# Key stage of a sparse-attention decoder layer: token tiles loaded in two layouts, without transposing DMAs

**Trace summary.** One profiled execution on the slowest core, in us unless ns is written; L12 is line 12 of the kernel. 1 busy time (PEld: TensorE's weight loads), 2 busy tenths in 40 slices (PEclk: granted clock), 3 DMA queues, 4 the chain that ended last, 5 costly groups with the idle time before them and its releaser, 6 DMA issues. The chain is left out here.

```text
span 2723.4 us, 46366 instructions; the slowest of 8 cores (2708.9 to 2723.4 us)
## 1 busy us (share of the span) xinstructions
PE 2393.8 (88%) x13416; PEld 1096.4 (40%) x13416; DVE 1196.5 (44%) x2651; ACT 1742.5 (64%) x2572; POOL 530.3 (19%) x441
## 2 busy tenths in 40 slices
PE   2588888887956899999999999999988779999999
PEld 1254444444422334344443444444333335444444
DVE  4444555554754413131331322333334446776676
ACT  0465666665435799999999999899888614111111
POOL 0112444342022000324232132130000011121110
PEclk8698888888978899999999999999999889999999
DMA  8999999993622101121201111110004053122203
GB/s 229 207 203 198 212 210 210 196 213 94 169 73 53 30 1 28 49 49 47 52 26 45 36 34 40 38 52 3 20 20 119 8 155 88 47 71 54 58 5 124
DMA packets 284421, 242.91 MB, mean 89 GB/s; under 512 B 208546, under 2 KB 241842, under 8 KB 283860
## 3 DMA queue, kind: packets, MB, share of 16 engines
q1 hardware_dynamic: 264660, 195.63, 30.0%
q0 software_dynamic: 19520, 44.31, 7.1%
HBM read 189.34 MB, written 25.45 MB: 79 GB/s over the span
## 5 line engine op out<-in xcount | busy, mean ns | idle before, releaser
L1915 ACT ACTIVATE PT<-bk 128x1024 bf16<-128x1024 f32 x1168 | 1138.7, 1024 | 157.9 <-PE bk L1769 97.7
L1769 PE MATMUL bk<-MQ,KTx 128*128 128x512 bf16 x2176 | 656.2, 382 | 24.8 <-DVE MQ L2066 15.6
L1788 PE MATMUL bk<-PT,Vreg 128*128 128x512 bf16 x2176 | 643.6, 379 | 11.0 <-DVE osb L2001 9.6
L588 PE MATMUL bk<-Wkv,xT 128*128 128x512 bf16 (+1 forms) x1024 | 239.4, 386 | 98.1 <-DMA xT<-xn 81.4
L1788 PEld LDWEIGHTS bk<-PT,Vreg 128*128 128x128 bf16 x2176 | 208.3, 97 | 283.1 <-issue 43.5
L2291 ACT ACTIVATE rst<-bk 128x512 f32<-128x512 f32 x128 | 76.5, 597 | 349.7 <-PE bk L2240 319.8
L1769 PEld LDWEIGHTS bk<-MQ,KTx 128*128 128x128 bf16 x2176 | 165.4, 98 | 254.4 <-issue 202.5
L2017 DVE TENSOR_SCALAR rsc<-bk 128x1 f32<-128x1 f32 x128 | 20.0, 156 | 498.7 <-PE bk L1811 487.6
L2255 PE MATMUL bk<-W2b,hid 128*128 128x512 bf16 x1024 | 222.3, 379 | 0.0
L698 ACT ACTIVATE xjunk<-Woutb 128x1024 bf16<-128x1024 f32 x128 | 135.5, 1059 | 104.6 <-DMA Woutb<-xr 90.2
L2369 DVE TENSOR_TENSOR KTx<-bk,KTx 128x512 f32<-128x512 f32 x256 | 175.8, 691 | 40.4 <-DVE KTx L2369 31.3
(11 more groups left out here) (242 smaller groups left out, 2860.7 us busy)
## 6 DMA issues: line engine op xcount, KB each, us to landing
Woutb<-xr SPq DMA_DIRECT2D x128, 512.0 KB, 5.4
wld<-w_ada POOLq DMA_DIRECT2D x64, 256.0 KB, 3.1
Vreg<-w_ff SPq DMA_DIRECT2D x32, 512.0 KB, 3.3
KTx<-xr SPq DMA_DIRECT2D x16, 512.0 KB, 5.6
out<-KTx SPq DMA_DIRECT2D x16, 512.0 KB, 2.7
KTx<-w_ada SPq DMA_DIRECT2D x2, 2048.0 KB, 22.0
xt_scr<-xT SPq DMA_DIRECT2D x16, 256.0 KB, 5.7
KTx<-w_in POOLq DMA_DIRECT2D x16, 256.0 KB, 6.8
```

Source lines behind the costliest of these rows:

```text
L588: e.matmul(o, lhsT=xT[q % 2][:, k, c0:c0 + 128], rhs=m.Wkv[:, k, 256:256 + n], start=(k == 0), stop=False)
L1769: mm = e.matmul(o, lhsT=lk, rhs=MQ[p][g][:, s_ // 16, :], start=True, stop=(mk is None))
L1788: mm = e.matmul(OB[g], lhsT=lv, rhs=PT[n % NPT][:, g * 512:(g + 1) * 512], start=(idx == 0), stop=(idx == nb - 1))
L1915: e.activation(out=PT[n % NPT][:], in_=SC[n % 2][:], func=AF.Exp).then_inc(a_e, 1)
```

**Starting point.**

| what | value |
|---|---|
| time, median of 3 runs | 2739.76 us |
| lowest and highest run | 2730.7, 2845.03 us |
| span of the profiled execution (slowest core) | 2723.4 us |
| spans of the 8 cores | 2708.9 to 2723.4 us |
| PE, DVE, ACT, POOL busy over the span | 88%, 44%, 64%, 19% |
| first and last matmul of L588 (tile projection) | 82.4 and 650.1 us |

**Task.**

```python
def rms_norm(x, g):
    xf = x.astype(jnp.float32)
    y = xf * lax.rsqrt(jnp.mean(xf * xf, axis=-1, keepdims=True) + EPS)
    return (y * g.astype(jnp.float32)).astype(x.dtype)

# x (1, 16384, 1024) f32
h = rms_norm(x, norm1_g[l]) * (1.0 + sc1) + sh1
...
proj = h @ w_in                       # 1024 x 1816
u, q, kc, vc, ksl, vsl, kw, vw, g = jnp.split(proj, splits, axis=-1)
k_cmp = rms_norm(compress_blocks(kv4(kc), *cmp_k), kc_gain)   # block MLP, 32 tokens, stride 16
v_cmp = compress_blocks(kv4(vc), *cmp_v)
k_sel = rms_norm(kv4(ksl), ks_gain)
k_win = rms_norm(kv4(kw), kw_gain)
...
attn_out = nsa_attention(q, k_cmp, v_cmp, k_sel, kv4(vsl), k_win, kv4(vw), gates)
x = x + ga1 * (jnp.concatenate([pool_out, attn_out], axis=-1) @ w_out)
h = rms_norm(x, norm2_g[l]) * (1.0 + sc2) + sh2
x = x + ga2 * (jnp.square(jax.nn.relu(h @ w_ff1[l])) @ w_ff2[l])
```

**Patch.** The host passes the token tiles a second time as `xf`, feature-major: for each tile 128 partitions of 8 x 128 f32. The key stage loads each tile in both layouts, 512 KB each, into three slots of each kind. ScalarE squares the token-major copy in place for the sums; the root of the tile's sum is now taken by the same instruction as the roots of the key norms of an earlier tile, and so is VectorE's reciprocal. TensorE transposes the reciprocal, broadcast along the free axis, in f32 with the identity, which leaves in a PSUM bank 128 x 128 values with the reciprocal of token t in column t on every partition. VectorE multiplies the feature-major tile by this bank and writes `xT` in bf16, one tile ahead of the projection. The transposing DMAs, `xn` and the scaling by a scalar are gone. The key transposes use banks 0 and 1 throughout, bank 7 holds the spread reciprocals, and the compression MLP's small outputs move to banks 2 and 3.

```diff
@@ -163,6 +163,7 @@
         return nc.dram_tensor(name, list(shape), dt, kind="ExternalInput").ap()
 
     m.xr = din("xr", [S, D])
+    m.xf = din("xf", [NT, 128, 1024])
     m.ccol_d = din("ccol", [128, 8])
     m.wada = din("w_ada", [D, 6 * D])
     m.bada = din("b_ada", [1, 6 * D])
@@ -238,7 +239,10 @@
                 m.W1c = [sb("W1c%d" % kv, [128, 32, 256], BF16, st) for kv in range(2)]
                 m.W2c = sb("W2c", [128, 2, 2, 64], BF16, st)
                 m.posT = sb("posT", [64, 2, 32], BF16, st)
-                m.d_x = [sem("kv_d_x%d" % j) for j in range(4)]
+                m.d_x, m.d_xf = [sem("kv_d_x%d" % j) for j in range(3)], [sem("kv_d_xf%d" % j) for j in range(3)]
+                m.xe = sb("xe", [128, 2 * D], F32, st)
+                slots = [m.early[:, j * D:(j + 1) * D] for j in range(4)] + [m.xe[:, j * D:(j + 1) * D] for j in range(2)]
+                m.xs, m.xfs = slots[0:3], slots[3:6]
                 m.d_w1 = sem("kv_d_w1")
                 m.wst = [m.big[64 * h:64 * h + 64, (1 - h) * 8192 + 4096:(2 - h) * 8192] for h in range(2)]
                 m.wbf = [m.KT[1 - h][64 * h:64 * h + 64, 0:8192] for h in range(2)]
...
@@ -339,8 +343,9 @@
                 e.dma_start(out=badm[:], in_=m.badam_d[:, :]).then_inc(d_const, 16)
         e.wait_ge(p_mod, 1)
         e.wait_ge(d_wst[3], 16)
-        for s in range(4):
-            e.dma_start(out=m.early[:, s * D:(s + 1) * D], in_=m.xr[s * 128:(s + 1) * 128, :]).then_inc(m.d_x[s], 16)
+        for s in range(3):
+            e.dma_start(out=m.xs[s], in_=m.xr[s * 128:(s + 1) * 128, :]).then_inc(m.d_x[s], 16)
+            e.dma_start(out=m.xfs[s], in_=m.xf[s, :, :]).then_inc(m.d_xf[s], 16)
 
     def pool(e):
         e.memset(ones[:], 1.0).then_inc(g_set, 1)
...
@@ -446,12 +451,10 @@
 
 
     cols, banks, ident, identb = m.cols, m.banks, m.ident, m.identb
-    NX, NG = 4, NT // 4
-    xs = [m.early[:, j * D:(j + 1) * D] for j in range(NX)]
-    xn = [sb("xn%d" % j, [128, D], BF16, st) for j in range(3)]
+    NX, NG = 3, NT // 4
+    xs, xfs = m.xs, [x.rearrange("p (k t) -> p k t", k=8) for x in m.xfs]
     xT = [sb("xT%d" % j, [128, 8, 512], BF16, st) for j in range(2)]
-    xst = sb("xst", [128, 4, 3], F32, st)
-    kst = [sb("kst%d" % j, [128, 3, 4], F32, st) for j in range(2)]
+    kst = [sb("kst%d" % j, [128, 3, 5], F32, st) for j in range(2)]
     sq = sb("sq", [128, 2, 128], F32, st)
     kn = [sb("kn%d" % j, [128, 2, 128], F32, st) for j in range(3)]
     kwst = [sb("kwst%d" % j, [128, 128 + 384 * j], BF16, st) for j in range(2)]
@@ -460,22 +463,20 @@
     B2c = sb("B2c", [128, 128], F32, st)
     cT = [[sb("cT%d_%d" % (kv, b), [128, 16, 129], BF16, st) for b in range(2)] for kv in range(2)]
     spill = sb("spill", [128, 2, 16], BF16, st)
-    xjunk = sb("xjunk", [128, 1024], BF16, st)
     hidT = sb("hidT", [128, 8, 128], BF16, st)
     ctok = sb("ctok", [128, 2, 2, 64], F32, st)
     ckn = sb("ckn", [128, 2, 64], F32, st)
     cst = sb("cst", [128, 3, 2], F32, st)
-    d_x, d_sv = m.d_x, [sem("kv_d_sv0"), sem("kv_d_sv1")]
+    d_x, d_xf, d_sv = m.d_x, m.d_xf, [sem("kv_d_sv0"), sem("kv_d_sv1")]
     d_kw, d_vw = [sem("kv_d_kw0"), sem("kv_d_kw1")], [sem("kv_d_vw0"), sem("kv_d_vw1")]
     d_w1, d_ov = m.d_w1, sem("kv_d_ov")
 
-    a_xs, a_xr, v_xr, v_xn = sem("kv_a_xs"), sem("kv_a_xr"), sem("kv_v_xr"), sem("kv_v_xn")
...
@@ -519,20 +520,21 @@
     STEPS = NT + 6
 
 
-    def by_pe(s):
-
-        return s % 8 in ()
-
-    def n_pe(s):
-
-        return sum(1 for u in range(s + 1) if by_pe(u))
-
-    def turned(e, s):
-
-        if by_pe(s):
-            e.wait_ge(v_tt, n_pe(s))
-        else:
-            e.wait_ge(d_t[s % 3], 16 * sum(1 for u in range(s % 3, s + 1, 3) if not by_pe(u)))
+    def has_x(s):
+
+        return 0 <= s + XA < NT
+
+    def has_k(s):
+
+        return 0 <= s - 1 < NT
+
+    def stat_cols(s):
+
+        return slice(0 if has_x(s) else 1, 1 + ((4 if window(s - 1) else 2) if has_k(s) else 0))
+
+    def n_rt(s):
+
+        return s + XA + 1
...
@@ -541,15 +543,9 @@
             e.wait_ge(p_p, 4 * (q - 1))
             e.wait_ge(d_sv[q % 2], 16 * (q // 2))
 
-    def sp_turn(e, s):
-        q, c0 = s // 4, (s % 4) * 128
-        e.wait_ge(v_xn, s + 1)
-        turn_free(e, q)
-        e.dma_start_transpose(out=xT[q % 2][:, :, c0:c0 + 128], in_=xn[s % 3][:]).then_inc(d_t[s % 3], 16)
-
     def sp_save(e, s):
         q = s // 4
-        turned(e, s)
+        e.wait_ge(v_xt, s + 1)
         if s % 8 == 0:
             e.dma_start(out=m.xt_scr[s // 8, :, :].rearrange("p (k t) -> p k t", k=8),
                         in_=xT[q % 2][:, :, (s % 4) * 128:(s % 4 + 1) * 128]).then_inc(d_sv[q % 2], 16)
@@ -558,20 +554,21 @@
             e.dma_start(out=m.hx_scr[i // 4, :, :, i % 4, :], in_=xT[q % 2][:, :, 480:512]).then_inc(d_sv[q % 2], 16)
 
     def sp(e):
-        for s in range(NT + 6):
-            if 0 <= s - NX < NT and not by_pe(s - NX):
-                sp_turn(e, s - NX)
-            if NX <= s < NT:
-                e.wait_ge(v_xn, s - NX + 1)
+        for s in range(NX, NT + 7):
+            if s < NT:
+                e.wait_ge(a_xs, s - NX + 1)
                 e.dma_start(out=xs[s % NX], in_=m.xr[s * 128:(s + 1) * 128, :]).then_inc(d_x[s % NX], 16)
+            if NX <= s - 3 < NT:
+                e.wait_ge(v_xt, s - 3 - NX + 1)
+                e.dma_start(out=m.xfs[s % NX], in_=m.xf[s - 3, :, :]).then_inc(d_xf[s % NX], 16)
             if s == 4:
                 e.dma_start(out=B2c[:], in_=m.b2_d[:, :].broadcast_to([128, 128])).then_inc(d_ov, 16)
                 e.wait_ge(g_one, 5)
                 for g in range(2):
                     e.dma_start(out=m.VO7[:, g, 66:322], in_=m.ov7_d[:, :]).then_inc(d_ov, 16)
                     e.dma_start(out=m.VOn[:, :, g, 66:132], in_=m.ovw_d[:, :, :]).then_inc(d_ov, 16)
-            if s >= 6 and s % 8 in (5, 6):
-                sp_save(e, s - 6)
+            if s >= 7 and s % 8 in (6, 7):
+                sp_save(e, s - 7)
         e.wait_ge(d_ov, 80)
         for j in range(2):
             e.wait_ge(d_sv[j], 16 * (NG // 2))
...
@@ -588,40 +585,33 @@
             e.matmul(o, lhsT=xT[q % 2][:, k, c0:c0 + 128], rhs=m.Wkv[:, k, 256:256 + n], start=(k == 0), stop=False)
         e.matmul(o, lhsT=m.onesb[0:33, :], rhs=m.brow2[0:33, 0:n], start=False, stop=True).then_inc(p_p, 1)
 
+    def pe_r(e, s):
+
+        e.wait_ge(v_rr, s + 1)
+        if s >= 1:
+            e.wait_ge(v_xt, s)
+        e.transpose(out=rbank, in_=kst[(s + 1) % 2][:, 2, 0:1].broadcast_to([128, 128]), identity=ident[:]).then_inc(p_r, 1)
+
     def pe_kt(e, s):
         q, c0 = s // 4, (s % 4) * 128
         e.wait_ge(v_kn, s + 1)
...
         if s % 4 == 0 and q >= 1:
-            e.wait_ge(v_kt, 2 * (q - 1) + 1)
+            e.wait_ge(v_kt, 2 * q)
             e.wait_ge(a_kt, q)
-        if s % 8 == 4 and n_pe(s + 3):
-            e.wait_ge(v_tt, n_pe(s + 3))
-        if s % 8 == 0 and cmp_done(2, s + 2):
-            e.wait_ge(v_c, CSTEPS * (cmp_done(2, s + 2) - 1) + 2)
-        if s % 8 == 0 and cmp_done(4, s + 2):
-            e.wait_ge(a_kc, cmp_done(4, s + 2))
-        bs, bw = kt_banks(q)
-        mm = e.transpose(out=bs[:, c0:c0 + 128], in_=kn[s % 3][:, 0, :], identity=ident[:])
+        mm = e.transpose(out=banks[0][:, c0:c0 + 128], in_=kn[s % 3][:, 0, :], identity=ident[:])
         if window(s):
-            mm = e.transpose(out=bw[:, c0:c0 + 128], in_=kn[s % 3][:, 1, :], identity=ident[:])
+            mm = e.transpose(out=banks[1][:, c0:c0 + 128], in_=kn[s % 3][:, 1, :], identity=ident[:])
...
-
-        e.wait_ge(v_xn, s + 1)
-        if s >= 8:
-            e.wait_ge(v_kt, 2 * (2 * (s // 8) - 1) + 2)
-        if n_pe(s) > 1:
-            e.wait_ge(v_tt, n_pe(s) - 1)
-        for k in range(8):
-            mm = e.transpose(out=tbank[:, k, :], in_=xn[s % 3][:, k * 128:(k + 1) * 128], identity=identb[:])
-        mm.then_inc(p_tt, 1)
 
     def pe_c(e, q):
         if q >= 1:
             e.wait_ge(a_c, q)
             e.wait_ge(v_cc, q)
         for h in range(2):
+            if h == 0 and cmp_done(4, 4 * q + 4):
+                e.wait_ge(a_kc, cmp_done(4, 4 * q + 4))
+            if h == 1 and cmp_done(2, 4 * q + 4):
+                e.wait_ge(v_c, CSTEPS * (cmp_done(2, 4 * q + 4) - 1) + 2)
             for k in range(8):
...
@@ -695,9 +683,17 @@
 
     def act_x(e, s):
         e.wait_ge(d_x[s % NX], 16 * (s // NX + 1))
-        e.activation(out=xjunk[:], in_=xs[s % NX], func=AF.Square, accum_out=xst[:, s % 4, 0:1]).then_inc(a_xs, 1)
-        e.wait_ge(a_xs, s + 1)
-        e.activation(out=xst[:, s % 4, 1:2], in_=xst[:, s % 4, 0:1], func=AF.Sqrt, scale=1.0 / D, bias=m.epsc[:, 0:1]).then_inc(a_xr, 1)
+        e.activation(out=xs[s % NX], in_=xs[s % NX], func=AF.Square, scale=0.25, accum_out=kst[(s + 1) % 2][:, 0, 0:1]).then_inc(a_xs, 1)
+
+    def act_rt(e, s):
+        t, c = kst[(s + 1) % 2], stat_cols(s)
+        if has_x(s):
+            e.wait_ge(a_xs, s + XA + 1)
```

(126 more changed lines are left out.)

1 line of the change is left out of this document (removed).

**Forecast.** The prediction took DMA engines to bound the key stage, their need per tile hardly moving at 4.0 to 4.2 us; a shorter path saving about 0.15 us a tile, 20 us in all, gave 2720 us, between 2672 and 2768 us.

**Outcome.** The edit cost 2.9% of the run time.

| | before | after |
|---|---|---|
| time, median (us) | 2736.55 | 2853.6 |
| lowest run (us) | 2730.7 | 2809.02 |
| span of the profiled run (us) | 2723.4 | 2812.3 |
| first and last L585 / L588 matmul (us) | 82.4, 650.1 | 83.4, 733.9 |

The ratio of after to before is 1.0286 (95% interval 1.0259 to 1.0314): slower by some 78 us (0.0286 of 2730). The median of after is so far above its lowest run because two of its four runs were disturbed by a lower clock on one die; the ratio leaves such runs out. The key stage alone is longer by 83 us, from 568 to 651 us between its first and last projection; what follows took 2073 us before and 2078 us after.

What follows compares the result with a forecast made beforehand.

Steps and rivals of the forecast that it cites:

- the DMA engines set the pace, and that their need of a tile stays at 4.0 to 4.2 us: Key stage: DMA stays the limit; removing transposing DMAs (1.65 us) and adding a 512 KB load (1.66 us) hardly moves it.
- the packets of the saves: Key stage DMA: saves of keys, values and xT make roughly 0.3 of the packets under 512 B, transposes the rest.
- one transpose of 0.35 us more on TensorE, 4.0 us a tile, still below DMA: Key stage, TensorE: one added 128x128 f32 transpose raises some 3.7 us a tile to about 4.0, still below DMA.
- waits for transposing DMAs turn into waits for the second load: Key stage, TensorE ahead of L588: 19.5 us of waits in 200 us become waits for the second load.
- a shorter path saves 0.15 us a tile, 20 us in all: Key stage: the shorter path between load and product takes about 0.15 us off each tile, 20 us in all.
- The room on VectorE and ScalarE: Key stage: VectorE has room at under 2.8 us a tile; ScalarE loses one small root.
- The product was put at 1.1 to 1.4 us: Key stage, VectorE: a product with a PSUM operand, 1.1 to 1.4 us by estimate, replaces an 866 ns scaling.
- The forecast's strongest way to the other side: Key stage loads run nearer 270 GB/s than 316; a tile costs 4.65 us of DMA, kernel 2775 us; slower by over 2%: 0.12.

**Why the prediction was wrong.**

**The main cause.** The kernel became slower, 1.0286 times the time before (1.0259 to 1.0314), because the new spreading transpose on TensorE and the product on VectorE wait for each other once a tile. There is one PSUM bank for the spread reciprocals, so TensorE may write the next ones only when VectorE's product has read the last; and there are two small statistics buffers, so VectorE's next reciprocal waits for that transpose. In 200 us of the key stage TensorE stood 32.9 us at the transpose for the product, and VectorE stood 39.3 us at the reciprocal for the transpose, and the pace went from 4.35 to 5.0 us a tile. With all the transposes but the first left out, and the loads, sums and products kept, the ratio fell to 1.0077 (1.0043 to 1.0111): that is 0.0209 of the 0.0286, 57 of 78 us. This leaves out the work of the transposes together with the waits; the next part takes the two apart.

**How much is waiting in line and how much is work.** Four statistics buffers instead of two, with the same work and loads, gave 1.0169 (1.0145 to 1.0194); with two banks as well, 1.0139 (1.0115 to 1.0163). So 0.0147, 40 us, of the slowdown came from the coupling of the two engines and not from added work or loads. The other 17 us of the transposes' share stay open: 128 transposes are 45.8 us of TensorE's busy time, but the version with two banks also took a bank from the projection, which then waited 30.8 us in 200 us for the key product. A version with both a free second bank and three projection banks was not tried.

The cost of the coupling is not all idle time. The key stage of four kernels from its first to its last projection (start:end, length, busy us of TensorE, of its weight loads, of VectorE, ScalarE and GpSimd, granted clock, DMA share, GB/s): before (core 2), changed (core 7), four statistics buffers (core 2), four buffers and two banks (core 7):
```profile
82.40:650.30 567.90, 478.58 (x3830) 247.35 (x3830) 285.46 (x772) 350.69 (x993) 180.46 (x134) 0.86 0.94 203
```
```profile
83.40:734.10 650.70, 526.01 (x3957) 275.99 (x3955) 317.65 (x652) 331.66 (x873) 177.02 (x134) 0.84 0.82 227
```
```profile
81.40:699.10 617.70, 504.13 (x3957) 266.31 (x3955) 316.98 (x652) 332.23 (x873) 177.07 (x134) 0.89 0.84 240
```
```profile
79.70:680.30 600.60, 484.54 (x3957) 252.91 (x3957) 316.03 (x652) 332.39 (x873) 177.08 (x135) 0.93 0.87 246
```
Of the 83 us that the change added to the stage, 47 are busy time of TensorE and 35 idle time (from 89 to 125 us). Four buffers and two banks took 50 us off the stage again with the same number of matmuls, and 41 of them are busy time: the same work ran at a granted clock of 0.93 instead of 0.84.

**The forecast that the DMA engines set the pace, and that their need of a tile stays at 4.0 to 4.2 us.** The size was about right: after the change a tile took 4.3 us of DMA time, 85.6% of 5.0 us. Within it the packets of the saves were put at 0.3 of the small ones, and 302 of 1324 a tile, 0.23, were left after the change. The conclusion was wrong. The forecast took the DMA engines to stay the limit, and their share fell from 0.96 to 0.85 instead. With half of each feature-major tile left out of the load the share fell to 0.64 and the ratio stayed at 1.0274 (1.0249 to 1.0298). The loads count the more, the less the two engines are tied: with four statistics buffers the half load took the ratio from 1.0169 to 1.0121, without transposes from 1.0077 to 0.9973. So the loads are the likely place of the other 0.0077, 21 us, since half of one of the two gives back more than that; it is not shown, and the longer product was never tested by itself.

**The step that failed: one transpose of 0.35 us more on TensorE, 4.0 us a tile, still below DMA.** The length was right (360 ns mean from 300 to 500 us, 45.8 us for all 128), and so was the sum: TensorE was busy 526.0 us for 128 tiles, 4.1 us a tile. (Before the change it was 3.7 us over the whole stage; the stretch cited for it, 132.56 of 160 us at 4.35 us a tile, gives 3.6.) But the pace was above both that and the 4.3 us of DMA. A new instruction in the middle of an engine's fixed order was priced by its length alone. Its two semaphore waits, for the product before it and by the reciprocals behind it, stood in the diff and were not followed. In one round that the trace shows, the transpose releases the reciprocal, and behind it stand the key product, the key sums, two evictions and a product of 1.20 us, before the next transpose may start: 3.76 us in all, with TensorE idle for the last 1.20.

**The forecast that waits for transposing DMAs turn into waits for the second load, and that a shorter path saves 0.15 us a tile, 20 us in all.** They turned into waits between engines, and the kernel lost 78 us. Before, TensorE stood 19.5 us in 200 us ahead of the projection for the transposing DMA. After, VectorE waited 2.8 us for feature-major loads, and TensorE 32.9 us for VectorE. The old path was longer in time, 5.6 us for a transposing DMA, but it ran with three `xn` buffers and a scaling three tiles ahead. The new one is short and has one buffer.

**The room on VectorE and ScalarE.** The product was put at 1.1 to 1.4 us and took 1.21. Both engines are busy only half of the time, VectorE for 100.03 and ScalarE for 104.16 of 200 us, as forecast. VectorE's share says nothing here, since the place of the product in its order, behind key sums and evictions, is what TensorE waits for.

**The clock, which the forecast left out.** The granted clock from 300 to 460 us fell from 0.86 to 0.83, and from 0.89 to 0.82 in the next 140 us. In the kernel without transposes it was 0.91 from 300 to 460 us, in the one with four buffers and two banks 0.97. The amount of waiting does not explain this: from 300 to 500 us TensorE waited 25 times for VectorE, 32.9 us, in the changed kernel, and 25 times, 30.8 us, in the one with two banks. Why the clock differs between them stays open. Two rounds of the changed kernel show both levels, the projection of eight 512-column matmuls at half clock and at full clock:
```profile
468.41 0.45 PE L593 MATMUL bk<-ident_s,kst 128*128 128x128 f32 x1 [1.57 <-DVE xT L798]
...
472.45 0.45 PE L593 MATMUL bk<-ident_s,kst 128*128 128x128 f32 x1 [1.13 <-DVE xT L798]
...
473.45 3.62 PE L585 MATMUL bk<-Wkv,xT 128*128 128x512 bf16 x8
...
481.73 1.89 PE L585 MATMUL bk<-Wkv,xT 128*128 128x512 bf16 x8
```
The first, 3.62 us, came behind two waits for VectorE, of 1.57 and 1.13 us; the second, 1.89 us, came when TensorE had not waited since the transpose of 472.45. Granted clocks of 0.5 and 1.0 are the levels of 1.2 and 2.4 GHz. The Trainium skill, page "TensorE: Matmul & The Clock Gate", Part 1, section "What's actually happening", says that the throttled state is the default and that activity releases it. The trace agrees in these two rounds: 3.62 us behind the waits, 1.89 us behind unbroken work.

**The forecast's strongest way to the other side** named the loads, at 270 GB/s, with 2775 us. The rate was near: 117.83 MB in 0.856 of 500 us are 275 GB/s while the DMA engines were busy. But the loads did not set the pace. The other side came, at about 2810 us, by another way, and so the range of 2672 to 2768 us missed it.

**What to carry to other kernels.**

When a change puts a new instruction into the fixed order of an engine, follow both of its semaphores round to where they come back, and add up the loop: the instruction, all that stands between the two in the other engine's order, and the way back. Busy shares and bandwidth sums do not see such a loop. Its two marks in a profile are a pair of engines of which each waits for the other, and a drop in the share of the engine that set the pace before. A buffer that one engine writes and another reads needs a second place before the step can run ahead, and moving writer and reader by the same number of steps does not stand in for it (it left the ratio at 1.0282). The second place has its price too: four statistics buffers gave back 0.0117, but a second bank that was taken from the projection gave no more than 0.0030 on top, within the intervals.

The Trainium skill, page "PSUM — Partial Sum Buffer", section "PSUM bank collisions raise a hardware error", says that a different address in the same bank and quadrant still collides. The transpose writes and the product reads all 128 partitions, so a second place for them has to be a second bank. No run here puts two in one bank.

**What the runs showed of the hardware.**

A transposing DMA of a bf16 tile of 128 x 1024 and a plain f32 load of the same tile, 512 KB, were close in DMA time. With one load and the transposing DMA a tile took 4.2 us of it (0.967 of 4.35 us), with two loads 4.3 us (0.856 of 5.0 us), the other transfers of a tile being the same, though the packets under 512 B fell from 1324 a tile to 302. Going from 103.70 to 117.83 MB in 500 us while the share fell, the engines moved more bytes in less busy time, but a tile needed as much of it as before.

VectorE's product of an f32 tile in SBUF with a bank of PSUM that is read eight times over took 1.21 us for 1024 elements a partition, against a mean of 0.87 us for the scaling by a scalar that it replaced.

The granted clock of TensorE and its idle time did not go together: 0.83 with 32.9 us of waiting in 200 us, and 0.97 with 30.8 us, the clocks from 300 to 460 us of the changed kernel and of the one with four statistics buffers and two banks.
